# A hybrid decoder layer on one core: router and token gather on the unnormed residual stream, one adaLN gate summed inside the routing chain

### What does this kernel compute?

```python
sc = silu(c)
mod = sc @ w_ada + b_ada            # 1024 x 6144
shift_a, scale_a, gate_a, shift_f, scale_f, gate_f = split(mod, 6)

h = rmsnorm(x, g_attn) * (1 + scale_a) + shift_a
proj = h @ w_in + b_in              # 1024 x 2304
o = concat(moba_attention(...), swa_attention(...))   # 16 heads of 64
x = x + gate_a * (o @ w_out + b_out)                  # x1 in the kernel

h = rmsnorm(x, g_ffn) * (1 + scale_f) + shift_f
logits = h @ w_router + b_router    # 1024 x 32
top_val, top_idx = top_k(logits, 4); top_w = softmax(top_val)
for e in range(32):
    gu = h @ w_gate_up[e] + b_gate_up[e]              # 1024 x 2048
    g, u = min(gu[:, :1024], 7), clip(gu[:, 1024:], -7, 7)
    y = ((u + 1) * (g * sigmoid(1.702 * g))) @ w_down[e] + b_down[e]
    moe += combine[:, e] * y
return rmsnorm(x + gate_f * moe, g_final)
```

### What does the change do?

- The last four chunks of the head change their order: the two of w_out come first, then ADA[10] and ADA[11] (GATE_F).
- GATE_F is no longer summed by VectorE in the attention. TensorE multiplies its chunks in half chunks with sc_wide (four strips of 32 rows) between the steps of the routing; in the opening of the first expert VectorE copies the strips, one matmul for each chunk sums them, and VectorE adds the bias row.
- The router works on transposes of x1 itself. Its weights are multiplied by mul_f and its constant part summed during head 10, and the root of the mean square is applied to the logits as a factor. The transposes and router products stand in pieces between the products of the output projection. The picking matrix carries the same factor, so the gather reads x_rows.
- b_out times its gate is added to x by VectorE in heads 3 to 8; GpSimd did it earlier.
- b_gate_up is loaded and split during the input projection and passed through a DRAM tensor, and not behind the attention. Its parts, sc_wide and b_out have buffers of their own, and xn_rows and the output rows lie in `late`.
- For the first expert, VectorE takes four of the eight tiles of gathered tokens and ScalarE the other four.

```diff
-                          ADA[10], ADA[11], ("out", 0), ("out", CW)]
+                          ("out", 0), ("out", CW), ADA[10], ADA[11]]
...
-        xn_rows = sb("xn_rows", [P, TT, D])
+        bgu_parts = sb("bgu_parts", [P, 2 * FF], BF16)
+        router_sums = sb("router_sums", [P, NE])[:, :]
+        b_out_sb = sb("b_out_sb", [P, D])
+        sc_wide = sb("sc_wide", [P, KT, 32])[:, :, :]
+        pick_strips = sb("pick_strips", [P, P])
...
+        xn_rows = late[:, 4096:6144].rearrange("p (t n) -> p t n", t=TT)
+        x1T = late[:, 2048:4096].rearrange("p (k n) -> p k n", k=KT)
+        out_rows = late[:, 0:2048].rearrange("p (t n) -> p t n", t=TT)
+        router_const = hT[:, 6, :].rearrange("p (k n) -> p k n", k=KT)
...
-            pool.wait_ge(x_turned, 4)
-            pool.dma_start(xn_rows[:, 0, :], b_out.partition_broadcast(P)).then_inc(b_out_in, 16)
-
-            pool.wait_ge(b_out_in, 16)
-            pool.wait_ge(ada_taken, 2)
-            pool.tensor_tensor(xn_rows[:, 0, :], xn_rows[:, 0, :], gates[:, 0, :], ALU.mult).then_inc(b_out_gated, 1)
-            pool.wait_ge(b_out_gated, 1)
-            for t in range(TT):
-                pool.tensor_tensor(x_rows[:, t, :], x_rows[:, t, :], xn_rows[:, 0, :], ALU.add
-                                   ).then_inc(b_out_added, 1)
...
+            a.wait_ge(line_out, 16)
+            a.dma_start(b_out_sb[:, :], b_out.partition_broadcast(P)).then_inc(b_out_in, 16)
+            a.dma_start(bgu_rest, b_gate_up.rearrange("e (q n) -> (e q) n", n=CW)).then_inc(bgu_in, 16)
+
+            def cut_bias(part):
+                a.activation(bgu_cut[:, part, :], bgu_rest, ACT.Copy).then_inc(part_cut, 1)
...
+                if job == 0:
+                    a.wait_ge(bgu_in, 16)
+                    cut_bias(0)
+                if job == 1:
+                    a.wait_ge(rest_ready, 1)
+                    cut_bias(1)
+                if job == 3:
+                    a.wait_ge(rest_ready, 2)
+                    cut_bias(2)
+                    a.wait_ge(part_cut, 3)
+                    a.dma_start(bias_parts.rearrange("a e (q n) -> (e q) a n", n=CW), bgu_cut).then_inc(parts_out, 16)
+                    a.wait_ge(parts_out, 16)
+                    a.dma_start(bgu_parts[0:3 * NE, :], bias_parts.rearrange("a e n -> (a e) n")).then_inc(bgu_in, 16)
...
-                if h == NH:
-                    for part in range(3):
-                        a.dma_start(bgu_rest[part * NE:(part + 1) * NE, :], b_gate_up).then_inc(bgu_in, 16)
...
-            a.wait_ge(bgu_in, 16 * 3)
-            a.activation(bgu_split[0:3 * NE, :], bgu_rest[0:3 * NE, :], ACT.Copy).then_inc(part_cut, 1)
-            a.wait_ge(rest_ready, 1)
-            a.activation(bgu_split[2 * NE:3 * NE, :], bgu_rest[2 * NE:3 * NE, :], ACT.Copy).then_inc(part_cut, 1)
...
+            def take_x1T(n):
+
+                for half, t in {1: X1_ORDER[0:2], 2: X1_ORDER[2:3], 3: X1_ORDER[3:4]}.get(n, ()):
+                    blocks = 4 if half == 0 else 2
+                    a.wait_ge(x1_turned, 2 * half + t + 1)
+                    a.activation(x1T[:, 4 * half:4 * half + blocks, t * P:(t + 1) * P],
+                                 turned[t][half][0][:, 0:blocks * P].rearrange("p (k n) -> p k n", k=blocks),
+                                 ACT.Copy).then_inc(h2_act, 1)
...
+            a.wait_ge(mod_f_ready, 1)
+            a.wait_ge(gathered, 2)
+            for k in range(4, KT):
+                last = a.activation(xT_e[:, 0, k, :], Y[:, (k % 4) * P:(k % 4 + 1) * P],
+                                    ACT.Identity, bias=add_f[:, k:k + 1], scale=mul_f[:, k:k + 1])
+            last.then_inc(xT_act, 1)
...
+            def cut_rest(part):
+                v.wait_ge(part_cut, part + 1)
+                v.tensor_tensor(bgu_rest, bgu_rest, bgu_cut[:, part, :], ALU.subtract).then_inc(rest_ready, 1)
...
+            def add_b_out(n):
+
+                if n == 0:
+                    v.wait_ge(b_out_in, 16)
+                cols = slice(n % 2 * CW, (n % 2 + 1) * CW)
+                if n < 2:
+                    link(v.tensor_tensor(b_out_sb[:, cols], b_out_sb[:, cols], gates[:, 0, cols], ALU.mult))
+                else:
+                    link(v.tensor_tensor(x_rows[:, n // 2 - 1, cols], x_rows[:, n // 2 - 1, cols], b_out_sb[:, cols],
+                                         ALU.add))
+
+            def fold_router():
+
+                link(v.tensor_tensor(router_const, wr_sb[:, :, :], add_f.unsqueeze(2).broadcast_to([P, KT, NE]),
+                                     ALU.mult))
+                v.tensor_tensor(wr_sb[:, :, :], wr_sb[:, :, :], mul_f.unsqueeze(2).broadcast_to([P, KT, NE]), ALU.mult
+                                ).then_inc(wr_ready, 1)
+                v.tensor_reduce(router_sums, router_const.rearrange("p k n -> p n k"), AX.X, ALU.add
+                                ).then_inc(const_ready, 1)
+                link(v.tensor_reduce(who[:, 0:NE], ident[:, :].rearrange("p (b n) -> p n b", n=NE), AX.X, ALU.add))
+                link(v.tensor_copy(who[:, NE:NE + 1], who[:, 0:1]))
...
-                for step in LATE_ADA.get(h, ()):
-                    ada_step(*step)
                 if h >= 5 and h % 2 == 1:
                     take_o((h - 5) // 2)
+                if 3 <= h < 9:
+                    add_b_out(h - 3)
+                if h == 10:
+                    v.wait_ge(mod_f_ready, 1)
+                    fold_router()
...
-                link(v.tensor_tensor(xn_rows[:, t, cols], mixer_bank[half][t][:, :], gates[:, 0, cols], ALU.mult))
-                v.tensor_tensor(x_rows[:, t, cols], x_rows[:, t, cols], xn_rows[:, t, cols], ALU.add
-                                ).then_inc(x1_ready, 1)
-
-            def normalise_rows(t):
+                parts = 2 if (half, t) == X1_ORDER[-1] else 1
+                width = CW // parts
+                for part in range(parts):
+                    cols = slice(half * CW + part * width, half * CW + (part + 1) * width)
+                    link(v.tensor_tensor(xn_rows[:, t, cols], mixer_bank[half][t][:, part * width:(part + 1) * width],
+                                         gates[:, 0, cols], ALU.mult))
+                    v.tensor_tensor(x_rows[:, t, cols], x_rows[:, t, cols], xn_rows[:, t, cols], ALU.add
+                                    ).then_inc(x1_ready if part == parts - 1 else x1_part, 1)
+
+            def invert_root(t):
                 v.wait_ge(roots, 2 + t)
                 link(v.reciprocal(stat[:, 12 + t:13 + t], stat[:, 10 + t:11 + t]))
-                v.tensor_scalar(xn_rows[:, t, :], x_rows[:, t, :], stat[:, 12 + t:13 + t], None, ALU.mult
-                                ).then_inc(xn1_ready, 1)
-
-            residual(0, 0)
-            residual(0, 1)
-            residual(1, 0)
-            normalise_rows(0)
-            residual(1, 1)
-            normalise_rows(1)
-            v.wait_ge(mod_f_ready, 1)
-            for t in range(TT):
-                v.wait_ge(x1_turned, 2 * t + 1)
-                for k in range(4):
-                    last = v.tensor_scalar(hT[:, k, t * P:(t + 1) * P], turned[t][0][:, k * P:(k + 1) * P],
-                                           mul_f[:, k:k + 1], add_f[:, k:k + 1], ALU.mult, ALU.add)
-                last.then_inc(h2_dve, 1)
-
-            v.wait_ge(pads, 3)
-            for t in range(TT):
+
+            def take_x1T(t):
+
+                v.wait_ge(x1_turned, 3 + 2 * t)
+                v.tensor_copy(x1T[:, 6:8, t * P:(t + 1) * P],
+                              turned[t][1][1][:, 2 * P:4 * P].rearrange("p (k n) -> p k n", k=2)).then_inc(h2_dve, 1)
+
+            def copy_strips(t):
+                v.wait_ge(strips_ready, t + 1)
+                v.tensor_copy(router_strips[t], strip_logits[t][:, 0:P]).then_inc(strips_copied, 1)
+
+            def choose(t):
                 v.wait_ge(logits_ready, t + 1)
-                link(v.tensor_tensor(logit[:, t, 0:NE], bank[t][:, 0:NE], br_sb[:, :], ALU.add))
+                link(v.scalar_tensor_tensor(logit[:, t, 0:NE], logits_out[:, t * NE:(t + 1) * NE],
+                                            stat[:, 12 + t:13 + t], br_sb[:, :], ALU.mult, ALU.add))
...
+            residual(0, 0)
+            v.wait_ge(const_summed, 1)
+            v.tensor_tensor(br_sb[:, :], bank[1][:, 0:NE], br_sb[:, :], ALU.add)
+            residual(0, 1)
+            residual(1, 0)
+            take_x1T(0)
+            copy_strips(0)
+            invert_root(0)
+            residual(1, 1)
+            v.wait_ge(pads, 3)
+            choose(0)
+            take_x1T(1)
+            copy_strips(1)
+            invert_root(1)
+            choose(1)
...
-                                               slot_of[:, t, bass.ds(first + i, 1)], None, ALU.is_equal)
+                                               slot_of[:, t, bass.ds(first + i, 1)], stat[:, 12 + t:13 + t],
+                                               ALU.is_equal, ALU.mult)
...
```

(189 more changed lines are left out.)

37 lines of the change are left out of this document (9 added, 28 removed).

### What did one profiled run look like?

The page is one execution under the profiler, slowest core; times in us unless marked ns, Lnnn a source line. Parts: engine busy times, 40 slices in busy tenths (PEclk is TensorE's granted clock), DMA queues, the critical chain, the costliest instruction groups (busy, mean ns, idle before and its releaser), DMA issues.

```text
span 1115.0 us, 19017 instructions
## 1 busy us (share of the span) xinstructions
PE 1005.7 (90%) x8006; PEld 660.0 (59%) x8006; DVE 319.9 (29%) x856; ACT 142.3 (13%) x285; POOL 12.5 (1%) x18
## 2 busy tenths in 40 slices
PE   5998889999999999999999998989899898999895
PEld 2767438666565656565656565655556565656562
DVE  1578845212121212121212121312212222213133
ACT  2102653000100010001000100010000100010002
POOL 0020000000000000000000000000000000000000
PEclk9899997999999999999999999999999999999999
DMA  9999962999999999999999999999999999999993
GB/s 375 403 418 410 427 196 86 420 421 426 427 427 427 427 427 429 427 430 429 427 429 427 430 426 431 427 430 428 428 429 427 430 428 429 428 430 429 427 429 143
DMA packets 38726, 450.03 MB, mean 404 GB/s; under 512 B 5494, under 2 KB 7848, under 8 KB 9416
## 3 DMA queue, kind: packets, MB, share of 16 engines
q1 hardware_dynamic: 38096, 447.56, 95.3%
q10 hardware_dynamic: 456, 1.52, 0.6%
q0 software_dynamic: 144, 0.52, 0.1%
HBM read 448.52 MB, written 1.07 MB: 403 GB/s over the span
## 4 chain that ended last, share of the span: by engine, by line
PE 63%; DMA 27%; DVE 5%; ACT 3%; issue 1%; SPq 0%; POOLq 0%; POOL 0%; DVEq 0%; ACTq 0%
PE bank L1079 28%; DMA ring<-w_experts 24%; PE bank L1144 15%; PE bank L1054 5%; PE bank L844 4%; PE bank L1046 3%; DMA ring<-w_head 2%; PE bank L1132 1%; ACT late L486 1%; PE bank L896 1%; DVE late L745 1%; DVE late L743 1%; PE bank L1075 1%; DVE ring L525 1%; DMA late<-b_gate_up 1%
## 5 line engine op out<-in xcount | busy, mean ns | idle before, releaser
L1079 PE MATMUL bank<-ring,late 128*64 128x256 f32 x4096 | 469.8, 380 | 17.4 <-DMA ring<-w_experts 17.3
L1079 PEld LDWEIGHTS bank<-ring,late 128*64 128x64 f32 x4096 | 286.9, 137 | 164.6 <-DMA ring<-w_experts 20.2
L1144 PE MATMUL bank<-ring,late 128*64 128x256 f32 x2048 | 229.8, 381 | 22.0 <-ACT late L486 22.0
L1144 PEld LDWEIGHTS bank<-ring,late 128*64 128x64 f32 x2048 | 143.5, 137 | 101.3 <-ACT late L486 29.6
L755 DVE COPY late<-bank 64x512 f32<-64x512 f32 x32 | 21.9, 683 | 244.1 <-PE bank L1144 244.1
L743 DVE TENSOR_SCALAR late<-bank 128x256 f32<-128x256 f32 x64 | 27.2, 425 | 200.9 <-PE bank L1079 200.9
L736 DVE TENSOR_SCALAR late<-bank 128x512 f32<-128x512 f32 x32 | 22.1, 692 | 216.9 <-PE bank L1079 216.9
L1046 PEld LDWEIGHTS bank<-late,xn_rows 128*128 128x128 f32 x544 | 63.4, 195 | 7.2 <-issue 6.2
L1046 PE MATMUL bank<-late,xn_rows 128*128 128x128 f32 x544 | 66.6, 282 | 0.9 <-DVE late L700 0.9
L1054 PE MATMUL bank<-late 128*128 128x512 f32 x128 | 59.5, 606 | 3.5 <-issue 3.5
L480 ACT ACTIVATE late<-late 128x512 f32<-128x512 f32 x32 | 20.2, 631 | 305.6 <-DVE late L736 305.6
(11 more groups left out here) (158 smaller groups left out, 466.3 us busy)
## 6 DMA issues: line engine op xcount, KB each, us to landing
ring<-w_experts SPq DMA_DIRECT2D x192, 2048.0 KB, 31.0
ring<-w_head SPq DMA_DIRECT2D x36, 1024.0 KB, 19.1
late<-bias_lines SPq DMA_DIRECT2D x1, 2048.0 KB, 31.3
x_rows<-x SPq DMA_DIRECT2D x2, 512.0 KB, 4.5
gates<-b_ada_row SPq DMA_DIRECT2D x2, 512.0 KB, 18.0
ring<-w_kv SPq DMA_DIRECT2D x2, 512.0 KB, 17.3
out<-xn_rows SPq DMA_DIRECT2D x2, 512.0 KB, 2.6
late<-b_gate_up ACTq DMA_DIRECT2D x3, 256.0 KB, 7.5
```

The source lines that it names most:

```text
L1079: last = pe.matmul(to[half * SLOTS:(half + 1) * SLOTS, c * QW:(c + 1) * QW], xT_e[:, e // 2 % 2, k, odd * SLOTS:(odd + 1) * SLOTS], ring[: ...
L1144: last = pe.matmul(Y[rows * SLOTS:(rows + 1) * SLOTS, c * QW:(c + 1) * QW], actT[:, blk * P + part * SLOTS:blk * P + (part + 1) * SLOTS], ...
```

### What were the times without the change?

| | |
|---|---|
| time, median of 3 runs (lowest to highest) | 1119.92 us (1116.56 to 1120.95) |
| profiled execution: its time, its span | 1116.69 us, 1115.0 us |
| TensorE matmul busy | 1005.7 us, 90% |
| VectorE busy | 319.9 us, 29% |
| ScalarE busy | 142.3 us, 13% |
| moved by DMA | 450.03 MB, mean 404 GB/s |
| chain that ended last, by engine | PE 63%, DMA 27%, DVE 5%, ACT 3% |
| DMA rate, 40 slices of 27.9 us: slices 5 to 9 | 427, 196, 86, 420, 421 GB/s |

### What was expected?

The prediction took the expert loop to be bound by the weight loads. Its terms, 7 + 5.5 + 0.5 - 2 = 11 us saved, led to a forecast of 1108.5 us, with a range from 1102 to 1115.5 us.

### What happened to the run time?

Change in run time: +1.2%.

| | before | after |
|---|---|---|
| time, median | 1119.41 us | 1131.51 us (1129.87 to 1136.86) |
| ratio to before, 95% interval | | 1.0115 [1.009, 1.014] |
| span of the profiled execution | 1115.0 us | 1128.1 us |
| first expert product begins | 185.43 us | 168.78 us |
| last product of the last expert | 1099.67 us | 1112.28 us |

A forecast was written before the change was run, and what follows sets the result against it.

The forecast's parts named there:

- All later loads move with it: Expert loop: experts run at the pace of weight loads, so using the first expert chunk earlier moves every later load.
- The sum of the parts, 11 us: Whole kernel: 7 us routing, 5.5 us attention and 0.5 us ahead of the gather saved, 2 us lost opening the experts.
- From the last piece of x1 to the router's result: Routing: the 10.8 us from x1 to the end of the router's products shrink to 4 us, 7 us saved.
- The attention without GATE_F's sums on VectorE: First six heads: VectorE is the limit; without 16 accumulating steps TensorE sets the pace and loses two sums, 5.5 us saved.
- the bias split moved away from the residual: Before the residual: removal worth some 4 us, taken back by transposes and strips between the output products, net 0.
- The step that TensorE sets the pace there: First six heads: VectorE, 9.72 of 10 us busy against TensorE's 7.64, stops being the limit; part of the 5.5 us.
- The steps ahead of the gather: Just before the gather: small steps there give 0.5 us.
- The opening of the first experts: Opening of the first expert: two gate sums and VectorE copies hold up the release of slots, 2 us lost.
- The way to the other side: Input projection: ScalarE and VectorE wait for the bias's DRAM round trip; attention starting 15 us late would give 1124 us.

### Why was the prediction wrong?

**The main cause.** The time was forecast to fall by 11 us, from 1119.92 to 1108.5 us, with a range from 1102 to 1115.5 us; it rose from 1119.41 to 1131.51 us. The change made the kernel slower because it lengthened TensorE's program ahead of the expert loop by 77 instructions, and not by any work that it added. The loop body, 1,838 instructions for four experts, then spans nine blocks of instruction memory instead of eight, and at each of six ways back TensorE stands while code is fetched, with nine packets on the instruction queue each time where there were none. That costs 48.5 us in all, of which 24.8 us reach the end. The changed kernel took 1131.51 us; with 44 instructions that do nothing put ahead it took 1107.98 us. The kernel before, with none of the change and 72 such instructions, took 1147.2 us, with 56 of them 1119.15 us and with 128 of them 1126.15 us.

**"All later loads move with it": this step failed.** The prediction took the loop for paced by the weight loads, whatever lies ahead of it, and so carried an earlier first chunk straight to the end. It gave the place of TensorE's code no term at all. With the stalls, four experts take 119.5 us in the changed kernel, more than the 117.5 us of the loads, and TensorE's program sets the pace. With the loop in a good place the step holds: the waits for weights are back (18.5 us; before 17.3 us), and the time falls by 10.6 us, to 1107.98 us, measured with 44 idle instructions put ahead.

**The sum of the parts, 11 us, came out at 12.2 us**, read at the end of the third expert (270.19 us before, 257.98 us after). That it is so near is in part luck: 3.7 us more were won than forecast, and 2.4 us more lost. (From 1119.92 us the sum gives 1108.9 us; 1108.5 us was stated.) The terms one by one:

- From the last piece of x1 to the router's result: forecast 4 us instead of 10.8 us. Measured 3.8 us. The 7 us are right.
- The attention without GATE_F's sums on VectorE, and the bias split moved away from the residual: forecast 5.5 us and nothing. The last piece of x1 came 7.5 us earlier (158.04 us against 165.57 us). Of that, 1.7 us were there at the first scores (95.80 us against 97.47 us), which no term had; from the scores to x1 it is 5.9 us, and no run parts the attention from the bias split. The step that TensorE sets the pace there held only in part: from 110 to 120 us VectorE is 9.65 of 10 us busy, and the chain passes through its additions of b_out (0.61 us each), which the change gave it.
- The steps ahead of the gather: forecast 0.5 us, measured 0.4 us (3.2 us instead of 3.6 us).
- Left out: the gather itself. It took 3.77 us at a granted clock of 1.00 and had taken 5.21 us, the part up to 182.8 us still at 0.50, after TensorE had had gaps waiting for the norm. With the start of the first expert's products right behind it that is 1.7 us. In the Trainium skill, the page "TensorE: Matmul & The Clock Gate" has the two levels, 1.2 and 2.4 GHz; the granted clocks of 0.50 and 1.00 here agree with them.
- The opening of the first experts: forecast 2 us lost, measured 4.4 us (of 16.65 us at the first product 13.9 us were left at the end of the first expert and 12.2 us at the end of the third). The 1.7 us lost in the third expert are not due to the gate sums: with nothing but 72 idle instructions the kernel before shows the same expert at 33.24 us, and it takes 31.59 us without them. They are a fall of the granted clock: in the changed kernel it is 0.50 from 236.0 to 239.4 us, and in the kernel before it stays at 1.00 through the same work 14 us later. In the changed kernel with 44 idle instructions it is 0.50 for 6.8 us, and the expert takes 34.93 us. What makes it fall in the one and not in the other, no run shows.

```profile
230.00:240.00 10.00, 10.00 (x41) 5.85 (x38) 1.38 (x2) 0.63 (x1) 0.00 (x0) 0.83 1.01 431
```

```profile
244.00:254.00 10.00, 10.00 (x52) 6.15 (x48) 1.39 (x2) 1.14 (x2) 0.00 (x0) 1.00 1.01 433
```

**The way to the other side was another.** The prediction feared that the bias parts, sent through DRAM in the input projection, would hold up the attention, with 1124 us. The first scores of the attention began at 95.80 us, before at 97.47 us, so the attention was not held up.

**Where the edge comes from.** In the kernel before, the instruction queue moved 21 packets of 16 KB, and TensorE ran 5,273 instructions with the loop's body counted once: some 250 for each packet. In the Trainium skill, the page "Runtime: NRT & Kernel Launch", section "Instruction fetch mechanics", gives TensorE an instruction memory of 128 KiB, or 2048 instructions, refilled in blocks of 16 KiB, or 256. The packets here agree, and so does the edge, by an estimate from these figures: 1,838 instructions fit eight blocks unless they begin more than 210 into one. In the changed kernel the second stall comes after some 34 weight loads and products of the body, so the head lay about 220 into its block; in the kernel before it lay 77 earlier, at about 144, which leaves room for 66 more. Shifts of 56 (1119.15 us) and 72 (1147.2 us) bracket that, and a shift of 128 (1126.15 us) passes the end of the block. The section also speaks of two cache lines only and says that a branch out of a window of two pages fetches its target anew. If that held for TensorE, every way back would stall; here none does while the body touches eight blocks (21 to 23 packets in the whole run), and the measurement decides.

### What carries over to other kernels?

A change ahead of a long loop can move the loop's code as well as its data. Where an engine's loop body nearly fills its instruction memory, look at the packets of the instruction queue and at idle time put down to "issue" behind each way back, before any buffer is blamed; then shift the loop by a few dozen idle instructions, in a place where the engine waits anyway, and measure again. A verdict on a change to such a kernel holds only with the loop in a good place in both versions: here the same edit makes the kernel 12 us slower or 11 us faster.

### What did the runs show of the hardware that was not expected?

- A loop of 1,838 TensorE instructions runs from its instruction memory with no fetch at all once it has gone round (21 packets in the whole run, none from 386.1 to 1099.5 us), and with 56 more when it begins 72 to 80 instructions further on: nine for each of six ways back, one for each block touched, and two more. In the changed kernel a way back then costs 6.8 to 8.6 us (up to 10.2 us in the kernel before, shifted by 72), and behind it comes a short stretch at a granted clock of 0.50. A packet itself takes 1.1 us; what fills the rest of stalls of 2.8 and 3.8 us, no view shows.
- The step is sharp and not monotonic: with the loop moved by 0 and 56 instructions the kernel is good, by 72, 77 and 80 bad, by 121, 128 and 133 good (121 and 133 are 44 and 56 put on top of the change's 77).
- An instruction of two satisfied waits in TensorE's queue costs about 0.108 us (13.84 us for 128, 8.67 us for 80), and nothing where TensorE waits for data anyway: the shift of 56 ahead of the first wait left the time at 1.0004 of before.
- The granted clock stayed at 1.00 through the shorter routing, where it had fallen to 0.50. The gather, of the same shapes in both, took 3.77 us instead of 5.21 us.
